# Depthwise convolution of a decoder step: four channel blocks as 32x32 tiles of diagonal taps on TensorE, decode rows as one product and its row sums

**Trace summary.** One profiled execution on the slowest core, in us unless ns is written; L12 is line 12 of the kernel. 1 busy time (PEld: TensorE's weight loads), 2 busy tenths in 40 slices (PEclk: granted clock), 3 DMA queues, 4 the chain that ended last, 5 costly groups with the idle time before them and its releaser, 6 DMA issues.

```text
span 2065.7 us, 41325 instructions
## 1 busy us (share of the span) xinstructions
PE 1876.1 (91%) x17387; PEld 1647.3 (80%) x17387; DVE 1215.9 (59%) x2110; ACT 499.7 (24%) x754; POOL 605.0 (29%) x548
## 2 busy tenths in 40 slices
PE   7999999999889997989999988999487979999993
PEld 5767688988865677989999986775276979999993
DVE  6248335464443308858385646899715777758463
ACT  2136111111112023322222233210133322222222
POOL 0000000000000024464545440893014355554541
PEclk8999899999977699999999998999798999999997
DMA  5212100000003021232322212210112213232311
GB/s 147 82 31 62 31 2 14 14 14 14 3 15 86 10 79 42 61 92 75 99 72 83 82 54 75 68 32 1 53 51 61 62 51 113 62 103 67 105 54 54
DMA packets 228793, 117.54 MB, mean 57 GB/s; under 512 B 26321, under 2 KB 226473, under 8 KB 228617
## 3 DMA queue, kind: packets, MB, share of 16 engines
q1 hardware_dynamic: 228035, 114.97, 19.7%
q10 hardware_dynamic: 598, 0.24, 0.0%
HBM read 109.23 MB, written 6.67 MB: 56 GB/s over the span
## 4 chain that ended last, share of the span: by engine, by line
PE 71%; DVE 20%; issue 4%; ACT 2%; DMA 1%; DVEq 1%; SPq 0%; POOL 0%; ACTq 0%
PE ps L818 33%; PE ps L495 24%; PE ps L631 11%; DVE arena L1721 7%; PE ps L572 2%; DVE arena L1307 1%; DVE tmp L1281 1%; DVE arena L1491 1%; DVE x L1311 1%; DVE arena L1645 1%; DVE arena L1493 1%; DVE arena L1649 1%; DVE hsplit L1314 1%; DVE arena L1497 1%; PE ps L506 1%
## 5 line engine op out<-in xcount | busy, mean ns | idle before, releaser
L818 PE MATMUL ps<-hsplit,wsplit 128*128 128x288 f32 x4224 | 567.6, 296 | 27.6 <-DVE hsplit L1314 26.7
L818 PEld LDWEIGHTS ps<-hsplit,wsplit 128*128 128x128 f32 x4224 | 563.7, 190 | 30.4 <-issue 19.7
L495 PE MATMUL ps<-arena 128*128 128x288 f32 (+2 forms) x1792 | 461.2, 421 | 13.7 <-ACT arena L1253 6.5
L495 PEld LDWEIGHTS ps<-arena 128*128 128x128 f32 (+2 forms) x1792 | 349.8, 196 | 123.6 <-issue 15.8
L1768 POOL TENSOR_TENSOR wsplit<-arena,wsplit 128x1024 fp32r<-128x1024 f32 x152 | 365.3, 2406 | 241.7 <-ACT wsplit L1144 241.5
L1756 POOL TENSOR_TENSOR tmp<-tmp 128x576 f32<-128x576 f32 x36 | 56.5, 1570 | 907.7 <-ACT tmp L954 907.0
L818 PE MATMUL ps<-hidsplit,wsplit 128*128 128x288 f32 x2112 | 288.1, 298 | 26.1 <-POOL wsplit L1768 22.5
L818 PEld LDWEIGHTS ps<-hidsplit,wsplit 128*128 128x128 f32 x2112 | 285.3, 192 | 28.3 <-issue 18.9
L631 PE MATMUL ps<-arena 64*64 64x64 f32 (+2 forms) x7200 | 260.6, 227 | 21.0 <-DVE arena L1491 12.5
L631 PEld LDWEIGHTS ps<-arena 64*64 64x64 f32 x7200 | 246.9, 141 | 34.1 <-DVE arena L1491 16.2
L1144 ACT ACTIVATE wsplit<-arena 128x1024 fp32r<-128x1024 f32 x152 | 158.5, 1054 | 257.8 <-PE ps L818 144.1
(11 more groups left out here) (191 smaller groups left out, 1628.9 us busy)
## 6 DMA issues: line engine op xcount, KB each, us to landing
arena<-ffn_w_in SPq DMA_DIRECT2D x88, 512.0 KB, 3.8
arena<-ffn_w_out SPq DMA_DIRECT2D x48, 384.0 KB, 3.5
arena<-conv_w_in SPq DMA_DIRECT2D x16, 512.0 KB, 3.9
arena<-rwkv_wk SPq DMA_DIRECT2D x8, 512.0 KB, 7.7
arena<-rwkv_wr SPq DMA_DIRECT2D x8, 512.0 KB, 3.9
arena<-rwkv_wv SPq DMA_DIRECT2D x8, 512.0 KB, 3.8
arena<-rwkv_wo SPq DMA_DIRECT2D x8, 512.0 KB, 4.7
arena<-ffn_w_out SPq DMA_DIRECT2D x16, 256.0 KB, 2.9
```

The source lines that it names most:

```text
L495: ins = pe.matmul(ps[0:m, o:o + HALF], lhs, rhs[:, HALF * z:HALF * z + HALF], start=st, stop=sp)
L818: ins = pe.matmul(ps[:, s + 512 * z:s + 512 * z + HALF], lhs(u, i), rhs[:, v, j, HALF * z:HALF * z + HALF], start=i == 0 and n == 0, stop= ...
```

**Timings so far.**

- median of 3 runs: 2074.81 us (2072.77 to 2075.5)
- the profiled execution: 2067.5 us
- its span, first to last instruction: 2065.7 us
- TensorE busy, of the span: 1876.1 us (91%)
- VectorE: 1215.9 us (59%)
- ScalarE: 499.7 us (24%)
- GpSimd: 605.0 us (29%)
- mean granted TensorE clock: 0.942

**Reference program.**

```python
def _causal_dwconv(x, buf, w, b):
    xp = jnp.concatenate([buf.astype(x.dtype), x], axis=1)
    y = lax.conv_general_dilated(xp, w[:, None, :].astype(x.dtype), window_strides=(1,),
                                 padding='VALID', dimension_numbers=('NWC', 'WIO', 'NWC'),
                                 feature_group_count=x.shape[-1])
    return y + b.astype(x.dtype), xp[:, xp.shape[1] - (w.shape[0] - 1):]

def _conformer_conv(x, buf, w_in, b_in, dw_w, dw_b, ln_w, ln_b, w_out, b_out):
    C = x.shape[-1]
    h = x @ w_in + b_in
    h = h[..., :C] * jax.nn.sigmoid(h[..., C:])
    h, new_buf = _causal_dwconv(h, buf, dw_w, dw_b)
    h = jax.nn.silu(_layernorm(h, ln_w, ln_b, LN_EPS))
    return h @ w_out + b_out, new_buf
```

**Change tried.**

- TensorE gets four whole blocks, 4 to 7 (`DW_PE`), prompt columns only. A diagonal 128x128 matrix becomes four 32x32 diagonals: taps are put in four groups of eight (`TAP_GROUP`, group q), and the matmul for row group i and tap group q uses the tile at rows 32 i and columns 32 ((i + q) % 4), so that a round of sixteen matmuls uses all sixteen tiles. Group q adds up in a PSUM bank of its own (two slots per block), with its channels rotated by 32 q partitions. ScalarE copies the three rotated sums to SBUF (`move_parts`), TensorE adds them to the first with permutation matrices (`join`), and ScalarE evicts with bias (`joined`).
- VectorE keeps blocks 0 to 3, prompt columns only, and takes the decode rows of all eight blocks: one product of 64 x 31 shifted views with the taps (`decode_rows`), row sums over the 31 (`decode_sum`), bias (`decode_bias`). `GLU_EVERY` becomes 15, and `newest` moves behind the taps.
- GpSimd does no convolution; it builds the diagonals, four products of 31 x 32 columns. ScalarE builds none.
- The constants lose a 128-column table and get three 128-column permutations and a 32-column eye: 288 columns more.

```diff
-DW_DVE, DW_POOL, DW_PE = (0, 2, 4, 6, 7), 1, (5, 3)
-DW_TAPS = {5: 20, 3: CW}
-DW_JOBS = [(kt, n) for kt in DW_PE for n in range(DW_TAPS[kt])]
+DW_DVE, DW_PE = (0, 1, 2, 3), (4, 5, 6, 7)
+TAP_GROUP = 8
...
-GLU_EVERY = 16
+GLU_EVERY = 15
...
-            job = 0
-            for m, kt in enumerate(DW_PE):
-                t = TB["dw"] + m
-                begin(t)
+
+            def tap_tiles(m):
+
+                kt, t = DW_PE[m], TB["dw"] + 2 * m
+                begin(t + 1)
                 pe.wait_ge(sm["glu_ready"], kt + 1)
-                for n in range(DW_TAPS[kt]):
-                    pe.wait_ge(sm["diag_ready"], job + 1)
-                    st, sp = n == 0, n == DW_TAPS[kt] - 1
-                    pe.matmul(ps[:, tset(t):tset(t) + SEQ], diag[:, job, :], gb[:, kt, n:n + SEQ], start=st, stop=sp)
-                    ins = pe.matmul(ps[:, tset(t) + SEQ:tset(t) + T].rearrange("p (b t) -> p b t", b=DB), diag[:, job, :],
-                                    gd[:, kt, :, n:n + DS], start=st, stop=sp)
-                    job += 1
-                ins.then_inc(sm["tile_full"], 1)
+                pe.wait_ge(sm["diag_ready"], m + 1)
+                for r in range(TAP_GROUP):
+                    for q in range(4):
+                        n = TAP_GROUP * q + r
+                        if n >= CW:
+                            continue
+                        o = tset(t + q // 2) + 512 * (q % 2)
+                        for i in range(4):
+                            rows_in, rows_out = slice(32 * i, 32 * i + 32), slice(32 * ((i + q) % 4), 32 * ((i + q) % 4) + 32)
+                            ins = pe.matmul(ps[rows_out, o:o + SEQ], diag[rows_in, m, n, :], gb[rows_in, kt, n:n + SEQ],
+                                            start=r == 0, stop=q > 0 and n + 1 == min(TAP_GROUP * q + TAP_GROUP, CW))
+                ins.then_inc(sm["dw_parts"], 1)
+
+            def join(m):
+
+                o = tset(TB["dw"] + 2 * m)
+                pe.wait_ge(sm["dw_moved"], m + 1)
+                for q in range(3):
+                    ins = pe.matmul(ps[:, o:o + SEQ], con[:, C_PERM + P * q:C_PERM + P * q + P], moved[:, m % 2, q, :], start=False, stop=q == 2)
+                ins.then_inc(sm["tile_full"], 2)
+
+            for m in range(len(DW_PE)):
+                tap_tiles(m)
+                if m:
+                    join(m - 1)
+            join(len(DW_PE) - 1)
...
-            product(TB["ln"], [(con[:, C_MEAN:C_MEAN + P], cvo[:, kt, :], [by[kt]]) for kt in (0, 2, 4, 6, 3, 1, 7, 5)])
+            by = {kt: (sm["conv_done"], m + 1) for m, kt in enumerate(DW_DVE)}
+            by.update({kt: (sm["tile_read"], TB["dw"] + 2 * m + 2) for m, kt in enumerate(DW_PE)})
+            pe.wait_ge(sm["dec_done"], KT)
+            product(TB["ln"], [(con[:, C_MEAN:C_MEAN + P], cvo[:, kt, :], [by[kt]]) for kt in (0, 1, 4, 5, 6, 2, 3, 7)])
...
-            for m, kt in enumerate(DW_PE):
-                take(TB["dw"] + m)
-                freed(f(cvo[:, kt, :], bank2(TB["dw"] + m), ACT.Identity, bias=pcol("conv_dw_b", kt)))
+
+            def move_parts(m):
+                t = TB["dw"] + 2 * m
+                act.wait_ge(sm["dw_parts"], m + 1)
+                if m >= 2:
+                    act.wait_ge(sm["tile_full"], t - 2)
+                for q in range(3):
+                    o = tset(t + (q + 1) // 2) + 512 * ((q + 1) % 2)
+                    ins = f(moved[:, m % 2, q, :], ps[:, o:o + SEQ], ACT.Copy)
+                ins.then_inc(sm["dw_moved"], 1)
+
+            def joined(m):
+                kt, t = DW_PE[m], TB["dw"] + 2 * m
+                take(t + 1)
+                f(cvo[:, kt, 0:SEQ], ps[:, tset(t):tset(t) + SEQ], ACT.Identity, bias=pcol("conv_dw_b", kt)).then_inc(sm["tile_read"], 2)
+
+            for m in range(len(DW_PE)):
+                move_parts(m)
+                if m:
+                    joined(m - 1)
+            joined(len(DW_PE) - 1)
...
+            def decode_rows(kt):
+
+                g = gd[:, kt]
+                seen = bass.AP(g.tensor, g.offset, [list(g.ap[0]), [NSTATE + DS, DB], [1, DS], [1, CW]])
+                dve.wait_ge(sm["glu_ready"], kt + 1)
+                if kt:
+                    dve.wait_ge(sm["dec_sum"], kt)
+                w = taps[:, kt].unsqueeze(1).unsqueeze(1).to_broadcast([P, DB, DS, CW])
+                v.tensor_tensor(window, seen, w, ALU.mult).then_inc(sm["dec_mul"], 1)
+
+            def decode_sum(kt):
+                o = cvo[:, kt, SEQ:T]
+                dve.wait_ge(sm["dec_mul"], kt + 1)
+                v.tensor_reduce(o, window.rearrange("p b t w -> p (b t) w"), mybir.AxisListType.X, ALU.add).then_inc(sm["dec_sum"], 1)
+
+            def decode_bias(kt):
+                o = cvo[:, kt, SEQ:T]
+                dve.wait_ge(sm["dec_sum"], kt + 1)
+                v.tensor_scalar(o, o, pcol("conv_dw_b", kt), None, ALU.add).then_inc(sm["dec_done"], 1)
+
+            done_glu, step, waiting, active, last = 0, 0, [(kt, 0) for kt in DW_DVE], [], {}
+            while waiting or active or done_glu < KT:
+                if not active or (step % GLU_EVERY == 0 and done_glu < KT):
+                    glu(done_glu)
+                    decode_rows(done_glu)
+                    done_glu += 1
+                    late = [decode_sum, decode_bias]
...
+            pool.wait_ge(sm["tile_full"], TB["gst"] + 4)
+            small_eye = con[:, C_EYE32:C_EYE32 + 32].unsqueeze(1).to_broadcast([P, CW, 32])
+            for m, kt in enumerate(DW_PE):
+                p.tensor_tensor(diag[:, m], small_eye, taps[:, kt].unsqueeze(2).to_broadcast([P, CW, 32]), ALU.mult).then_inc(sm["diag_ready"], 1)
             ffn(1)
```

More of the change, by code:

```diff
@@ L70, in constants @@
     c[:, C_MEAN:C_MEAN + P] = 1.0 / D
-    c[:, C_HEAD:C_HEAD + P] = (i[:, None] // HS == i[None, :] // HS)
+    for n in range(3):
+        c[(i + 32 * (n + 1)) % P, C_PERM + P * n + i] = 1.0
+    c[i, C_EYE32 + i % 32] = 1.0
     same = s[:, None] // DS == t[None, :] // DS
@@ L1704, in _ @@
-                    if n:
-                        dve.wait_ge(sm["tile_read"], TB["dw"] + 1)
-                    active.append([kt, n])
-                if not active:
-                    continue
-                if not waiting and not turned:
-                    newest()
-                    turned = True
-                step += 1
-                kt, n = active.pop(0)
-                cd = cvo[:, kt, SEQ:T].rearrange("p (b t) -> p b t", b=DB)
-                w = pcol("conv_dw_w", n * KT + kt)
@@ L1717, in _ @@
-                for part, dst, src in ((0, cvo[:, kt, 0:SEQ], gb[:, kt, n:n + SEQ]), (1, cd, gd[:, kt, :, n:n + DS])):
-                    if (kt, part) in last:
-                        dve.wait_ge(sm["vec_done"], last[kt, part])
-                    if n:
-                        ins = v.scalar_tensor_tensor(dst, src, w, dst, ALU.mult, ALU.add)
-                    else:
-                        ins = v.tensor_scalar(dst, src, w, pcol("conv_dw_b", kt), ALU.mult, ALU.add)
-                    if n == CW - 1 and part:
-                        ins.then_inc(sm["conv_done"], 1)
-                    else:
-                        seq(ins)
-                        last[kt, part] = done[0]
@@ L1729, in _ @@
-                if n < CW - 1:
-                    active.append([kt, n + 1])
+                    active.append(list(waiting.pop(0)))
+                while late or active:
+                    if late:
+                        late.pop(0)(done_glu - 1)
+                    if active:
+                        kt, n = active.pop(0)
+                        step += 1
+                        w = pcol("conv_dw_w", n * KT + kt)
+                        dst, src = cvo[:, kt, 0:SEQ], gb[:, kt, n:n + SEQ]
+                        if n:
+                            dve.wait_ge(sm["vec_done"], last[kt])
+                            ins = v.scalar_tensor_tensor(dst, src, w, dst, ALU.mult, ALU.add)
+                        else:
+                            ins = v.tensor_scalar(dst, src, w, pcol("conv_dw_b", kt), ALU.mult, ALU.add)
+                        if n == CW - 1:
+                            ins.then_inc(sm["conv_done"], 1)
+                        else:
+                            seq(ins)
+                            last[kt] = done[0]
+                            active.append([kt, n + 1])
+                    if not late:
+                        break
@@ L1731, in _ @@
+            newest()
             dve.wait_ge(sm["tile_read"], TB["ln"] + 1)
[L1732 to L1733 removed]
+            dve.wait_ge(sm["conv_done"], len(DW_DVE))
             after()
```

51 lines of the change are left out of this document (14 added, 37 removed).

**After the run.** The edit saved 1.6% of the run time.

The changed kernel takes 2041.07 us (median of 4 runs, 2036.61 to 2043.91) against 2074.14 us for the kernel before beside it: a ratio of 0.9839, 95% interval 0.9818 to 0.9859. The forecast was 2039 us. The profiled execution took 2043.91 us, with a span of 2042.0 us and a mean granted clock of 0.944; TensorE is busy for 1871.2 us of it (92%), VectorE for 1170.3 (57%), GpSimd for 504.9 (25%).

The account below looks back on a forecast made before the run. VectorE's taps were taken to bound the stage before the output product `co`; starting it 36.9 us earlier, plus costs of 0.4, 0.6 and 0.5, gave -35.4 us, off the 2074.8 us median: 2039 us, range 2031 to 2066.

Parts of the forecast that it names:

- VectorE leaves the chain, TensorE becomes the end: Convolution stage: VectorE's last tap at 1408.8 and `newest` at 1409.8, before TensorE's last join at 1429.7 us.
- the decode product: Decode rows on VectorE: a 1984-element product per block, priced at 2.2 us.
- Sixteen tiles at 7.6 us a block: TensorE's taps: 248 passes per block, issued at 30.8 ns each, take 7.6 us.
- The look ahead: TensorE's taps: how far past blocked passes it starts later ones; sixteen tiles need a look over about eight.
- eight: Rival: only eight tiles work side by side, 13.3 us a block, 2062 us in all; chance 0.11.
- four: Rival: only four tiles work side by side, 26.7 us a block, 2116 us in all; chance 0.18.
- strict order: Rival: no matmul starts ahead of an earlier one, two tiles run, 53 us a block, 2221 us; chance 0.03.
- the estimate of 10.6 times: TensorE's taps by the skill's figure for sixteen 32x32 tiles: 124 x 0.86/10.6 = 10.1 us a block.
- Joins: After each block's taps on TensorE: three full-array calls, 2.6 us.
- Transposes to `co`: From the `go` transposes at 1429.8 over stores and weight load to the output product at 1466.0 us.
- The other small costs: Larger constants at the start, 0.4 us taken; lower TensorE clock at `co`, 0.5 us taken.
- GpSimd's products beside VectorE's adds: Before the GLU product: building diagonals slows VectorE's residual adds by 1.34/0.86, mostly hidden; 0 to 3 us, 0.6 taken.

Follow-up runs that it names:

- e_decode_as_taps: Changed kernel with the decode rows back as 64-wide taps of all eight blocks on VectorE, without product and row sum: 2038.91 us, ratio 0.9817.
- e_four_tiles: Changed kernel with all 31 taps of a block on four 32x32 tiles, no moved parts or joins: 2104.01 us, ratio 1.0136.
- e_diag_later: Changed kernel with GpSimd building the diagonal taps only when the norm ahead of the GLU product is done: 2038.02 us, ratio 0.9823.

**Why the prediction was right, and where it was not.**

The time came out 2 us from the forecast, but the stage that it priced at -35.4 gave -28.0. Step by step, `co` against the first ConvFFN:

- *VectorE leaves the chain, TensorE becomes the end*: right. The last tap on VectorE ended at 1423.65 and `newest` at 1424.66, 14.9 us later than I had them, still ahead of the transposes at 1435.49. The mis-sized term is the decode product, 3.78 us for 2.2; I had given bounds only for the row sum, which took the 2.2. So a round of 15 taps took 17.0 us instead of 15.5, and VectorE didn't keep up with TensorE's pair every 15.85. From the first GLU block to the last tap it took 12 us more than I had, and that block came 2.9 us later; there was that much to spare. The form of the decode rows gained nothing: e_decode_as_taps is as fast. What relieved VectorE is 124 tap steps instead of 166 and GpSimd's rest (that alone, with its block on VectorE, gained 16.4 us).
- *Sixteen tiles at 7.6 us a block*: 16.23 and twice 8.63, 33.5 instead of 30.4, so 3.1 us late. A little over half of it is the last pass of each of the three stretches, 0.59 us, for which I had no term; the rest is the pace, 32.5 ns a pass once under way for 30.8. That the rate of the earlier trace rows isn't TensorE's own limit the half columns showed.
- *The look ahead*: none of the rivals of eight, four or strict order came true; TensorE kept 13.2 tiles at work with two passes of each tile behind one another in the program; the first sixteen passes of a block start within 0.12 us, while a tile takes 0.43 us from one pass to its next. The Trainium skill, TensorE: Matmul & The Clock Gate, section Part 3: Packing small matmuls — row/col tiling, would by the estimate of 10.6 times give 10.1 us a block; the measured 8.63 is better. The Trainium skill, TensorEngine Tiling (Array Packing), section Restrictions and Gotchas, says that different row tiles cannot access one PSUM bank at the same time; the trace doesn't agree, the four of e_four_tiles shared one at full rate (0.108 us a pass).
- *Joins*: 2.79 us each for 2.6. The GLU product took 127.44 us instead of 126.76.
- *Transposes to `co`*: 35.27 us (from 1435.66, where the chain has them) instead of 36.2, over the weights, as forecast; the weights really bind, since moving them gained 5.7 us in spite of the stop in the taps.
- *The other small costs*: the larger constants cost nothing that shows (TensorE's first large product starts at 30.77 instead of 30.75, I took 0.4). The first 256 passes of `co` take 0.7 us more than before, I took 0.5 for the lower clock.
- *GpSimd's products beside VectorE's adds*: the step that failed. I took 0.6 us, bounded at 3; the GLU product started 6.1 us later in the stage (484.5 us behind the first ConvFFN instead of 478.3). Each of four adds took the time of one GpSimd product, 2.38 us, as the chain above shows, instead of 0.67 to 0.73: not slowed by 1.34/0.86 but one for one, and with nothing on TensorE to hide it, since the norm's last sums start only behind the last add. With the products moved behind the norm (e_diag_later) the GLU product starts 477.9 us behind the first ConvFFN again. The Trainium skill, SBUF — State Buffer, section Who interferes with whom, says that a VectorE instruction with two SBUF inputs contends with a GpSimd instruction that reads SBUF, over a port pair with an exclusive lock; the trace agrees (GpSimd's products stand 2.4 us apart beside the adds, 2.0 us alone in e_diag_later).

Sum up to `co`: -36.9 + 3.1 + 0.7 - 0.9 + 6.1 = -27.9, the 28.0 found (the joins and the waits between the blocks came out within 0.3 us of the forecast). The measured 33 us needs 5 more. Of these, 4.0 lie ahead of the first ConvFFN in the two profiles, where the granted clock between 650 and 710 is 0.51 to 0.53 in the one and 0.57 to 0.58 in the other; the starts in the table (775.94 to 783.59) don't go by the edits. Whether this change has a part in it stays open, so the nearness of the total to the forecast is partly luck.

**What to carry to other kernels.**

Before an engine is given a share of work as a relief, compare what its neighbour's instructions take beside it and without it: here the kernel's stage got 16.4 us shorter when the relief was taken away. A mean over a group of instructions that ran partly under contention is no price for one without it; split it in time first. When a bound moves, look at what the old bound covered: stores queued ahead of a weight load, and products queued beside a chain, became the next 13 us.

**What was not expected of the hardware.**

- Four 32x32 tiles that write one PSUM bank run fully side by side (0.108 us a pass), eight too (53.7 ns a pass), sixteen don't quite (32.5 ns, 13.2 at work).
- With 256-column passes on sixteen tiles TensorE stopped for up to 1.1 us behind 128 passes, and went on 1.2 to 1.4 us after a 16 KB instruction load had ended; these loads came 3.4 to 4.0 us apart.
- A VectorE tap of 64 columns took 271 to 283 ns in 116 of 161 cases, and some 705 or some 1425 in 43, all of these while GpSimd was at work.
- A VectorE product with one operand at a stride of 8 elements took 3780 ns for 1984 elements, 2225 with it at a stride of one.
- One stretch of 576 passes takes 75.04 or 76.96 us at the same granted clock of 1.00.
